# The last feed-forward's end cut by token halves, with GpSimd as a second engine for the residual

**Profile.** The page is one execution under the profiler, slowest core; times in us unless marked ns, Lnnn a source line. Parts: engine busy times, 40 slices in busy tenths (PEclk is TensorE's granted clock), DMA queues, the critical chain, the costliest instruction groups (busy, mean ns, idle before and its releaser), DMA issues.

```text
span 1706.2 us, 37916 instructions; the slowest of 8 cores (1696.5 to 1706.2 us)
## 1 busy us (share of the span) xinstructions
PE 1605.0 (94%) x14064; PEld 1293.4 (76%) x14064; DVE 840.1 (49%) x1790; ACT 745.1 (44%) x1173; POOL 516.4 (30%) x966
## 2 busy tenths in 40 slices
PE   5656999999999999999999999999999999999995
PEld 3434877888878887888778888788877888788884
DVE  5635654435643565355653656534654455535312
ACT  2545356333555325543345335554255533464111
POOL 2401433323234332323423243122233422222220
PEclk9957999999999999999999999999999999999998
DMA  9933998986669968648957698577597974535542
GB/s 219 243 71 105 199 195 177 157 206 208 169 139 196 272 173 207 152 147 240 235 155 170 197 226 199 103 134 225 160 193 175 209 250 141 149 114 166 173 132 95
DMA packets 127059, 301.69 MB, mean 177 GB/s; under 512 B 23424, under 2 KB 36864, under 8 KB 126592
## 3 DMA queue, kind: packets, MB, share of 16 engines
q0 software_dynamic: 90688, 246.67, 60.1%
q1 hardware_dynamic: 36192, 52.60, 9.9%
HBM read 289.30 MB, written 70.97 MB: 211 GB/s over the span
## 4 chain that ended last, share of the span: by engine, by line
PE 82%; ACT 5%; DMA 4%; DVE 4%; issue 2%; SPq 2%; POOL 0%; DVEq 0%; ACTq 0%; POOLq 0%
PE pf L95 52%; PE pm L95 29%; ACT L101 3%; DMA WR<-w_in_u 3%; SPq L131 2%; DVE NTMP L112 1%; ACT RSTM L101 1%; DMA UDX<-FFR 1%; ACT TMPF L101 1%; DVE FFR L104 1%; DMA WR<-w_down_u 1%; DMA XB<-xT 0%; DVE XB L104 0%; ACT FFR L101 0%; DVE HF L112 0%
## 5 line engine op out<-in xcount | busy, mean ns | idle before, releaser
L95 PE MATMUL pf<-HF,WR 128*128 128x272 bf16 x5632 | 675.8, 279 | 7.4 <-ACT TMPF L101 6.7
L95 PEld LDWEIGHTS pf<-HF,WR 128*128 128x128 bf16 x5632 | 546.4, 98 | 118.2 <-issue 16.9
L131 POOL DMA_DIRECT2D WR<-wb x530 | 284.7, 539 | 749.5 <-PE pf L95 483.3
L95 PE MATMUL pf<-ACTB,WR 128*128 128x272 bf16 x2816 | 333.3, 279 | 0.2 <-DMA WR<-w_down_u 0.2
L95 PEld LDWEIGHTS pf<-ACTB,WR 128*128 128x128 bf16 x2816 | 274.4, 98 | 52.3 <-issue 1.9
L95 PE MATMUL pm<-H,WR 128*128 128x272 bf16 x2240 | 272.4, 280 | 18.2 <-DMA WR<-w_in_u 5.0
L104 DVE TENSOR_TENSOR ACTB<-pf,TMPF 128x544 bf16<-128x544 f32 x176 | 127.4, 724 | 295.7 <-PE pf L95 216.6
L95 PEld LDWEIGHTS pm<-H,WR 128*128 128x128 bf16 x2240 | 216.5, 98 | 70.2 <-issue 30.9
L101 ACT ACTIVATE TMPF<-pf 128x544 f32<-128x544 f32 x176 | 109.7, 623 | 308.6 <-PE pf L95 277.2
L101 ACT ACT_TABLE_LOAD x116 | 148.8, 1283 | 72.8 <-PE pm L95 41.3
L101 ACT ACTIVATE MR<-pm 128x544 f32<-128x544 f32 (+4 forms) x184 | 94.7, 524 | 184.9 <-PE pm L95 184.6
(11 more groups left out here) (124 smaller groups left out, 1312.9 us busy)
## 6 DMA issues: line engine op xcount, KB each, us to landing
WR<-wb POOLq DMA_DIRECT2D x498, 256.0 KB, 3.8
wb<-WR POOLq DMA_DIRECT2D x158, 256.0 KB, 7.3
WR<-w_down_u POOLq DMA_DIRECT2D x64, 256.0 KB, 5.9
WR<-w_gate_u POOLq DMA_DIRECT2D x43, 256.0 KB, 6.4
WR<-w_up_u POOLq DMA_DIRECT2D x43, 256.0 KB, 6.7
WR<-w_in_u POOLq DMA_DIRECT2D x40, 256.0 KB, 9.7
XB<-xT SPq DMA_DIRECT2D x32, 272.0 KB, 9.8
x<-FFR SPq DMA_DIRECT2D x32, 272.0 KB, 10.3
```

The lines of the kernel that those rows point to most:

```text
L95: return Ins(self.h and self.h.matmul(out, lhsT=lhsT, rhs=rhs, start=start, stop=stop))
L131: return Ins(self.h and self.h.dma_start(out=out, in_=in_))
```

**Old kernel.**

| | us |
|---|---|
| median of 3 runs | 1704.07 (1703.01 to 1704.48) |
| the profiled execution, slowest core | 1706.2 |
| spans of the 8 cores in it | 1696.5 to 1706.2 |
| TensorE busy | 1605.0 (94%) |
| VectorE busy | 840.1 (49%) |
| ScalarE busy | 745.1 (44%) |
| GpSimd busy | 516.4 (30%) |
| DMA packets, share of 16 engines | 60.1% software queue, 9.9% hardware queue |

**Task.**

```python
def rmsnorm(x, g):
    y = xf * lax.rsqrt(jnp.mean(xf * xf, axis=-1, keepdims=True) + EPS)
    return (y * g.astype(jnp.float32)).astype(x.dtype)
...
        x = x + rmsnorm(mix, norm_mix_post[l])
        h = rmsnorm(x, norm_ffn_pre[l])
        ff = (jax.nn.silu(h @ w_gate[l]) * (h @ w_up[l])) @ w_down[l]   # 1024 -> 2816 -> 1024
        x = x + rmsnorm(ff, norm_ffn_post[l])
```

**Modification.** In the last feed-forward (g = LAST = 7) the down blocks 0 to 3 stay as they were. Then follow blocks 4, 5, 6, 7 for the first half of the tokens, block 5 for the second half, the norm's statistics of the first half, blocks 6, 7 and 4 for the second half, and the statistics of the second half. The three weight units of block 4 are loaded a second time ("again"). The first halves go to the PSUM banks that the mixer no longer uses. For these half blocks ScalarE squares first and copies second, and the copy multiplies by the norm's gain. After each half's statistics VectorE does blocks 0 to 4 and GpSimd, which before only started DMAs, does blocks 5, 6 and 7: three multiplies of FF with RSTF into TMPF, then three additions of XB, each on 128x272 elements in float32. Each half block is stored on its own, 136 KB; the last three of the second half are started by ScalarE, the others by SyncE.

```diff
+LAST = 2 * NTILE - 1
+POOL_K = (5, 6, 7)
@@ ffn_steps
-    for m in range(8):
+    for m in range(4 if g == LAST else 8):
         st += [("d", g, m, 0), ("d", g, m, 1)]
+    if g == LAST:
+        st += [("e", g, m, 0) for m in (4, 5, 6, 7)] + [("e", g, 5, 1), ("t4", g, 0)]
+        st += [("e", g, m, 1) for m in (6, 7, 4)] + [("t4", g, 1)]
@@ units_of
+    if kind == "e" and (step[3] == 0 or step[2] == 4):
+        return [(g, "again" if step[3] else "down", step[2], i) for i in range(3)]
@@ gpsimd, behind the loop that loads the weights
+            x, nt = XB[LAST % 2], [TMPF[i // 2][:, (i % 2) * 272:(i % 2 + 1) * 272] for i in range(3)]
+            for a in range(2):
+                cols = slice(a * 272, (a + 1) * 272)
+                for i, k in enumerate(POOL_K):
+                    pool.wait_ge(dve_done, ("x2", LAST, 7))
+                    pool.wait_ge(act_done, ("rs", 4, LAST, a))
+                    pool.wait_ge(dve_done, ("fu", LAST, 21))
+                    if a == 1:
+                        pool.wait_ge(pool_done, ("x4", LAST, k, 0))
+                    pool.tt(nt[i], FF[:, k, cols], RSTF[:, cols], ALU.mult).then_inc(pool_done, ("nt", LAST, k, a))
+                for i, k in enumerate(POOL_K):
+                    pool.wait_ge(pool_done, ("nt", LAST, k, a))
+                    pool.tt(FF[:, k, cols], x[:, k, cols], nt[i], ALU.add).then_inc(pool_done, ("x4", LAST, k, a))
@@ tensor
+            def end_bank(m, a):
+                if a == 0:
+                    return mbank, m % 4
+                return fbank, (3, 0, 1, 2)[m - 4]
+            def down_half(g, m, a):
+                banks, bank = end_bank(m, a)
+                f = banks.take(pe, ("Fe", g, m, a), bank, 1, act_done, ("ff", g, m, a))
+                kind = "again" if m == 4 and a == 1 else "down"
+                for j in range(22):
+                    name = (kind, m, j // 8)
+                    wait_unit(pe, g, *name)
+                    pe.wait_ge(dve_done, ("fu", g, j))
+                    mm = pe.matmul(f[:, 0:272], unit(g, *name)[:, (j % 8) * 128:(j % 8 + 1) * 128], ACTB[:, j, a * 272:(a + 1) * 272],
+                                   j == 0, j == 21)
...
+            def end_stats(g, a):
+                f = mbank.take(pe, ("nst", 4, g, a), a, 1, act_done, ("ln", 4, g, a))
+                for i, k in enumerate((0, 1, 2, 3, 5, 6, 7, 4)):
+                    pe.wait_ge(act_done, ("sq", 4, g, k) if k < 4 else ("sq", 4, g, k, a))
+                    mm = pe.matmul(f[:, 0:272], ONEB[:], SQF[:, k, a * 272:(a + 1) * 272], i == 0, i == 7)
@@ scalar
+            def down_half(g, m, a):
...
+                act.act(SQF[:, m, cols], f, AF.Square).then_inc(act_done, ("sq", 4, g, m, a))
+                act.act(FF[:, m, cols], f, AF.Copy, scale=pc(P_G4 + g // NTILE * 8 + m)).then_inc(act_done, ("ff", g, m, a))
+            def end_stats(g, a):
...
+                act.act(RSTF[:, cols], mbank.of(("nst", 4, g, a))[:, 0:272], AF.Ln, scale=1.0 / 1024.0, bias=EPSC[:, 0:1]).then_inc(
+                    act_done, ("ln", 4, g, a))
+                act.wait_ge(act_done, ("ln", 4, g, a))
+                act.act(RSTF[:, cols], RSTF[:, cols], AF.Exp, scale=-0.5).then_inc(act_done, ("rs", 4, g, a))
+                for k in POOL_K if a == 1 else ():
+                    act.wait_ge(pool_done, ("x4", g, k, 1))
+                    act.dma(yT[:, g % NTILE, k, cols], FF[:, k, cols]).then_inc(y_out)
@@ vector
+            def end_norm(g, a):
+                cols = slice(a * 272, (a + 1) * 272)
+                for i, k in enumerate((0, 1, 2, 3, 4)):
+                    dve.wait_ge(act_done, ("rs", 4, g, a))
+                    nt = ntmp(i % 2, ("x4", g, k, a))[:, cols]
+                    if k < 4:
+                        dve.stt(nt, FF[:, k, cols], pc(P_G4 + g // NTILE * 8 + k), RSTF[:, cols], ALU.mult, ALU.mult).then_inc(
+                            dve_done, ("nt", g, k, a))
+                    else:
+                        dve.wait_ge(act_done, ("ff", g, 4, a))
+                        dve.tt(nt, FF[:, k, cols], RSTF[:, cols], ALU.mult).then_inc(dve_done, ("nt", g, k, a))
+                    dve.wait_ge(dve_done, ("nt", g, k, a))
+                    dve.tt(FF[:, k, cols], XB[g % 2][:, k, cols], nt, ALU.add).then_inc(dve_done, ("x4", g, k, a))
@@ sync
-                if i >= 2:
+                if i - 2 == LAST:
+                    for a in range(2):
+                        cols = slice(a * 272, (a + 1) * 272)
+                        for k in range(5 if a else 8):
+                            sp.wait_ge(*((pool_done if k in POOL_K else dve_done), ("x4", LAST, k, a)))
+                            sp.dma(yT[:, LAST % NTILE, k, cols], FF[:, k, cols]).then_inc(x_out[k])
+                elif i >= 2:
```

More of the change, by code:

```diff
@@ L2 @@
 from contextlib import ExitStack
+from itertools import zip_longest
 import concourse.bass as bass
@@ L176, in ffn_steps @@
         st += [("g", g, j), ("u", g, j)]
-    for m in range(8):
+    for m in range(4 if g == LAST else 8):
         st += [("d", g, m, 0), ("d", g, m, 1)]
+    if g == LAST:
+        st += [("e", g, m, 0) for m in (4, 5, 6, 7)] + [("e", g, 5, 1), ("t4", g, 0)]
+        st += [("e", g, m, 1) for m in (6, 7, 4)] + [("t4", g, 1)]
     return st
 def tail_steps(g):
+    if g == LAST:
+        return []
     return [("stats", g, 4)] + [("r4", g, k) for k in range(8)]
@@ L238, in schedule @@
         at = 0
-        for step, n in zip(ffn, places(engine, i)):
+        for step, n in zip_longest(ffn, places(engine, i)[:len(ffn)], fillvalue=0):
             order += mix[at:at + n] + [step]
@@ L466, in build_program @@
         slot_of = dict(units)
-        pe_done, act_done, dve_done = Tally("pe_done"), Tally("act_done"), Tally("dve_done")
+        pe_done, act_done, dve_done, pool_done = Tally("pe_done"), Tally("act_done"), Tally("dve_done"), Tally("pool_done")
         w_in_slot = [Tally("w_in_slot%d" % i, 16) for i in range(NSLOT)]
@@ L472, in build_program @@
         x_in = [[Tally("x_in%d_%d" % (b_, k), 16) for k in range(8)] for b_ in range(2)]
+        y_out = Tally("y_out", 16)
         x_out = [Tally("x_out%d" % k, 16) for k in range(8)]
@@ L481, in build_program @@
         udx_in = [Tally("udx_in%d" % c, 16) for c in range(2)]
-        outs = x_out + hs_out + [cpa_out, cpb_out, cpd_out, csa_out, csb_out, csd_out, hp_out]
-        tallies = [pe_done, act_done, dve_done] + w_in_slot + [cst_in, par_in, pw_in, id_in, sa_in, sb_in, sd_in]
+        outs = x_out + [y_out] + hs_out + [cpa_out, cpb_out, cpd_out, csa_out, csb_out, csd_out, hp_out]
+        tallies = [pe_done, act_done, dve_done, pool_done] + w_in_slot + [cst_in, par_in, pw_in, id_in, sa_in, sb_in, sd_in]
         tallies += [t for b_ in x_in for t in b_] + sh_in + udx_in + wb_out + outs
@@ L509, in source @@
                 l, kind, i = name[0] // NTILE, name[1], name[2]
-                if kind == "down":
+                if kind in ("down", "again"):
                     k0, nk = PIECES[name[3]]
@@ L531, in gpsimd @@
             for i, (name, slot) in enumerate(units):
-                unit_key = (name[0] // NTILE,) + name[1:]
+                unit_key = (name[0] // NTILE, "down" if name[1] == "again" else name[1]) + name[2:]
                 src, copy, w = source(name)
@@ L750, in down @@
                 mm.then_inc(pe_done, *([("Fd", g, m)] + [("used", (g, "down", m, i)) for i in range(3)] if a == 1 else []))
+            def end_bank(m, a):
[12 more added lines that the diff above has]
+                                   j == 0, j == 21)
+                last = m == 4 or a == 1
+                mm.then_inc(pe_done, *([("Fe", g, m, a)] + ([("used", (g, kind, m, i)) for i in range(3)] if last else [])))
+            def end_stats(g, a):
[3 more added lines that the diff above has]
+                    mm = pe.matmul(f[:, 0:272], ONEB[:], SQF[:, k, a * 272:(a + 1) * 272], i == 0, i == 7)
+                mm.then_inc(pe_done, ("nst", 4, g, a))
             steps = {"stats": stats, "ac": ac, "au": au, "ab": ab, "bp": bp, "dg": dg, "da": da, "bw": bw, "cv": cv, "cq": cq,
+                     "e": down_half, "t4": end_stats,
                      "cf": cf, "gg": gg, "ln1": ln1, "v": v, "ca": ca, "cb": cb, "hn": hn, "wo": wo, "g": gate, "u": up,
@@ L932, in down @@
                 act.act(halves(SQF[:, m]), f, AF.Square).then_inc(act_done, ("sq", 4, g, m))
+            def down_half(g, m, a):
+                banks = mbank if a == 0 else fbank
+                f = banks.of(("Fe", g, m, a))[:, 0:272]
+                cols = slice(a * 272, (a + 1) * 272)
+                act.wait_ge(pe_done, ("Fe", g, m, a))
+                act.wait_ge(x_out[m], ("x", g - 1))
+                act.act(SQF[:, m, cols], f, AF.Square).then_inc(act_done, ("sq", 4, g, m, a))
+                act.act(FF[:, m, cols], f, AF.Copy, scale=pc(P_G4 + g // NTILE * 8 + m)).then_inc(act_done, ("ff", g, m, a))
+            def end_stats(g, a):
```

(9 more changed lines are left out.)

**Outcome.** Run time stayed within half a per cent, down by 0.45%.

| | before | after |
|---|---|---|
| median, us | 1703.53 (6 runs) | 1696.36 (6 runs) |
| ratio, 95% interval | | 0.9955 [0.9942, 0.9968] |
| slowest core of the profiled execution, us | 1706.2 | 1693.6 |
| last down matmul to the end of the span, us, median of 8 cores | 20.30 (20.28 to 20.37) | 12.61 (12.58 to 12.64) |
| last VectorE operation to the end of the span, us | 3.23 | 2.89 |

A forecast was written before the change was run, and what follows sets the result against it. TensorE alone bounds the last feed-forward up to 1685.9 us, then a serial tail. Savings of 7.5 (VectorE), 1.3 and 0.5 us (ScalarE) make 9.3; less 1 for GpSimd, 8.3: forecast 1695.8 us, range 1693.3 to 1699.5.

The forecast's parts named there:

- TensorE: the sums run earlier, the last one ends about when it did: Last feed-forward: eight of sixteen sums run earlier, the down product ends 0.9 us later, the last sum at about the same time.
- ScalarE: 1.8 us less for the table load and the half-width Ln and Exp: Tail: table load pulled under the matmuls, 1.3 us less; half-width Ln and Exp, 0.5 us more saved.
- VectorE: five half pairs at 0.96 us, 4.8 us in all: Tail: five half-width multiply-and-add pairs replace eight full ones of 12.3 us, 7.5 us less.
- GpSimd: 0.75 us an operation, in parallel, and 1 us in all for slowness or disturbance: After Exp: six half-width operations cost 4.5 us, finishing beside VectorE; 1 us charged for slower ones or mutual disturbance.
- Stores: no more than 2.1 us to land: Output stores: half as big, each should land in no more than 2.1 us.
- No stall for the second load of block 4: Block 4's weight reload: about 6 us of matmuls (52) before its use, loads landing in 3.0 us, so no stall.
- The way to slower, GpSimd at 2.35 us an operation: Tail: GpSimd needs 14 us per half, time near 1711 us; slower by over 0.2% given 0.04.

**Why the prediction was right, and the step that was off.**

The forecast was 8.3 us less, 1695.8 us. Measured were 1696.36 us and a ratio of 0.9955 [0.9942, 0.9968], 7.7 us less (5.5 to 9.9). The tail below is the time from the end of the last down matmul to the end of the span; the readings are of the profiled core before and after.

**The main cause is the first token half's place under the matmuls.** With the first half's statistics, root, residual and stores moved behind the last down matmul, and all else of the change kept, the time was 1704.9 us, 1.0014 [1.0003, 1.0026] of the kernel before, and the tail behind that matmul 21.0 us instead of 12.6. With GpSimd's share given back to VectorE the kernel took 1696.3 us and the tail 12.56 us, so the second engine added nothing. With GpSimd's share alone, on whole tiles, the time was 1.0005 [0.9993, 1.0016] of before.

**TensorE: the sums run earlier, the last one ends about when it did.** Held: eight sums, 0.94 us, lie ahead of the last down product, and the last sum ends 0.93 us behind it, before 1.86.

**ScalarE: 1.8 us less for the table load and the half-width Ln and Exp.** Held. From the last sum to the end of Exp it was 2.83 us (1687.76 to 1690.59) and is 1.10 us (1681.93 to 1683.03), 1.7 us less.

**VectorE: five half pairs at 0.96 us, 4.8 us in all. This term was mis-sized.** The price of a pair is right for VectorE alone, 0.95 us where GpSimd stood still. Beside GpSimd a pair took 1.83 us, and the five took 7.3 us (1683.40 to 1690.71). So this term gave 5.0 us and not 7.5. They also started 0.3 us late, since the first half's pairs, stretched in the same way, were done only at 1683.29.

**GpSimd: 0.75 us an operation, in parallel, and 1 us in all for slowness or disturbance.** The price was right, 0.73 us with VectorE idle. The 1 us was not: three pairs beside GpSimd took 5.5 us instead of 2.85, 2.6 us lost for 2.85 saved. Moving VectorE's second operand and product to PSUM brought its operations back to 0.44 and 0.50 us with GpSimd running, which shows that the turns are over operands read from SBUF: the additions wrote to SBUF as before and still fell from 0.81 to 0.44 us. The Trainium skill, "SBUF — State Buffer", section "Who interferes with whom", states this: a VectorE instruction with two SBUF inputs contends with a GpSimd instruction that reads SBUF, and with at most one SBUF input it does not. Both halves of the rule agree with these runs, 0.99 against 0.50 us for the same multiply. The Trainium skill, on the same page in its section "SBUF: two separate sides", states that the engine that starts first holds the shared ports for its whole instruction and the other blocks. By that alone one operation of each would take 0.73 + 0.47 = 1.20 us, an estimate from the times alone; 0.92 us was measured, so some of the time of the two did overlap here, and the measurement decides. Which part overlaps no run shows.

**Stores: no more than 2.1 us to land.** They landed in 1.8 us, and the end came 2.9 us behind VectorE's last operation instead of 3.2: 0.3 us that the sum left out.

**No stall for the second load of block 4.** Held: 66 down matmuls in a row took 7.81 us, 0.118 us each.

**The way to slower, GpSimd at 2.35 us an operation**, did not come: its operations took 0.93 to 0.95 us in the mean. No row of the kernel before stood behind the 2.35.

The terms as measured: 1.7 (root) + 5.0 (VectorE) - 0.3 (late start) + 0.3 (end) = 6.7 us, what the traced tail shows net. Against the sum of 8.3 two errors stand, 2.5 us too much for VectorE with only 1 us held back for it, and 0.3 us too little for the stores. The measured 7.7 us with its interval holds both 6.7 and 8.3, so the timed runs alone don't tell them apart; the traces do, and the mean span of the eight cores, 6.9 us shorter, points the same way. That 1696.36 lies only 0.6 us from the forecast is in part luck: the terms behind it were 1.6 us too large in sum.

**What to carry to other kernels.**

When the end of a kernel is a serial chain behind the last matmuls, cut it along an axis on which that chain is independent, and order the matmuls so that one part's reductions come while the other part still multiplies: here putting the hidden half back behind the matmuls cost 8.4 us of tail, and with nothing hidden the kernel with token halves and GpSimd's share was 0.14% slower than the kernel before. A second elementwise engine should be priced beside the first and not alone: as long as both read two operands from SBUF, giving three of eight blocks to GpSimd bought nothing. Free PSUM banks are a place for one of VectorE's operands. And GpSimd should stop before VectorE at the very end of a program: in these kernels the end came no sooner than 5.0 us behind GpSimd's last operation, but 2.8 us behind VectorE's.

**What the runs showed of the hardware that was not expected.**

- GpSimd and VectorE, each with two SBUF inputs of 272 float32 columns: 0.73 and 0.44 to 0.50 us alone, 0.93 to 0.95 and 0.81 to 0.99 us side by side. At 544 columns VectorE rose from 0.73 and 0.78 to 1.66 and 1.85 us. With one of VectorE's inputs in PSUM both kept their lone pace.
- No span here ended sooner than 5.0 us behind GpSimd's last operation: it was 5.0 to 5.1 us on all eight cores of two kernels, and 5.7 us or more in the others that used GpSimd. What fills this time no row shows. Against that, 2.75 to 2.8 us behind VectorE's last operation were enough for a 136 KB store and the end, and 3.2 us for a 272 KB one.
- Reading one float32 operand from PSUM, and in the multiply writing the result there too, cost VectorE nothing at this size: additions took 438 ns against 442, multiplies 501 against 496.
